# Sample cross-attention of a decoder trunk on column tiles: four tiles of 32 columns instead of one block of 64

**Trace summary.** The page is one execution under the profiler, slowest core; times in us unless marked ns, Lnnn a source line. Parts: engine busy times, 40 slices in busy tenths (PEclk is TensorE's granted clock), DMA queues, the critical chain, the costliest instruction groups (busy, mean ns, idle before and its releaser), DMA issues.

```text
span 4410.1 us, 69655 instructions; the slowest of 8 cores (4389.2 to 4410.1 us)
## 1 busy us (share of the span) xinstructions
PE 3968.4 (90%) x23224; PEld 2157.8 (49%) x23224; DVE 2119.0 (48%) x4111; ACT 1103.1 (25%) x2162; POOL 522.3 (12%) x855
## 2 busy tenths in 40 slices
PE   5999878978898899899998899889999899899997
PEld 3566443434455556555654444334444555554443
DVE  3433544642354545653454455553335565444444
ACT  2211221213331212323221211223223132332111
POOL 0000112311100112100010112211000012000000
PEclk9999989989999999999999999999999999999999
DMA  8366333457634233334343334446653333422543
GB/s 173 61 125 111 70 72 68 93 100 117 113 69 77 55 66 70 70 67 73 62 83 69 64 68 91 93 96 115 107 93 69 64 59 69 78 49 49 96 86 84
DMA packets 118733, 363.00 MB, mean 82 GB/s; under 512 B 14560, under 2 KB 31968, under 8 KB 110944
## 3 DMA queue, kind: packets, MB, share of 16 engines
q0 software_dynamic: 75888, 303.74, 39.8%
q1 hardware_dynamic: 42512, 54.81, 4.3%
HBM read 631.41 MB, written 24.24 MB: 149 GB/s over the span
## 4 chain that ended last, share of the span: by engine, by line
PE 79%; DVE 7%; DMA 6%; issue 4%; ACT 3%; POOLq 1%; SPq 0%; POOL 0%; DVEq 0%; ACTq 0%
PE ps L705 37%; PE ps L718 18%; PE ps L761 3%; PE ps L830 3%; PE ps L984 2%; PE ps L843 2%; PE ps L1098 2%; PE ps L890 2%; DVE hT L1461 2%; DMA nrs<-arena 2%; PE ps L781 2%; PE ps L692 1%; DMA arena<-arena 1%; DVE xT L1443 1%; POOLq L1996 1%
## 5 line engine op out<-in xcount | busy, mean ns | idle before, releaser
L705 PE MATMUL ps<-hT,fring 128*128 128x362 bf16 (+2 forms) x10240 | 1926.2, 347 | 86.5 <-DVE hT L1461 44.3
L705 PEld LDWEIGHTS ps<-hT,fring 128*128 128x128 bf16 x10240 | 1002.6, 99 | 931.5 <-issue 148.1
L1475 DVE TENSOR_TENSOR gT<-silu,ps 128x362 bf16<-128x362 f32 (+2 forms) x640 | 378.5, 594 | 1470.2 <-PE ps L705 1090.2
L1443 DVE SCALAR_TENSOR_TENSOR xT<-ps,xT 128x512 f32<-128x512 f32 (+3 forms) x1520 | 875.2, 595 | 280.0 <-PE ps L718 147.9
L718 PE MATMUL ps<-gT,fring 128*128 128x362 bf16 (+2 forms) x5120 | 969.3, 347 | 42.0 <-DVE xT L1443 31.5
L718 PEld LDWEIGHTS ps<-gT,fring 128*128 128x128 bf16 x5120 | 500.0, 99 | 467.8 <-issue 79.7
L1153 ACT ACTIVATE silu<-ps 128x362 f32<-128x362 f32 (+2 forms) x640 | 332.3, 522 | 1285.0 <-PE ps L705 1273.4
L1816 POOL DMA_DIRECT2D fring<-wf x384 | 207.0, 541 | 2414.0 <-PE ps L705 1608.2
L1461 DVE SCALAR_TENSOR_TENSOR hT<-xT,params_sb,rstd 128x512 bf16<-128x512 f32 (+1 forms) x320 | 191.8, 672 | 17.2 <-ACT rstd L1144 17.2
L843 PE MATMUL ps<-mring,hT 128*128 128x512 bf16 x512 | 125.9, 390 | 25.7 <-DMA mring<-wm 18.8
L830 PE MATMUL ps<-arena,mring 128*128 128x512 bf16 (+1 forms) x640 | 125.0, 349 | 20.3 <-DVE xT L1443 13.8
(11 more groups left out here) (163 smaller groups left out, 2613.4 us busy)
## 6 DMA issues: line engine op xcount, KB each, us to landing
fring<-wf POOLq DMA_DIRECT2D x384, 512.0 KB, 7.0
mring<-wm POOLq DMA_DIRECT2D x56, 1024.0 KB, 10.9
arena<-cmk POOLq DMA_DIRECT2D x32, 512.0 KB, 7.6
arena<-cmv POOLq DMA_DIRECT2D x32, 512.0 KB, 7.7
xT<-x SPq DMA_DIRECT2D x4, 2048.0 KB, 28.5
arena<-sret SPq DMA_DIRECT2D x32, 256.0 KB, 3.7
nrs<-arena SPq DMA_DIRECT2D x32, 256.0 KB, 3.8
y<-xT SPq DMA_DIRECT2D x8, 1024.0 KB, 4.3
```

The lines of the kernel that those rows point to most:

```text
L705: ins = pe.matmul(ps[:, 0:n], lhsT=wv[:, k, (fc % 2) * 128:(fc % 2 + 1) * 128], rhs=fhv(m, p, k, t), start=(k == 0), stop=(k == 7))
L1443: return dve.scalar_tensor_tensor(out=x, in0=ps, scalar=scale, in1=x, op0=ALU.mult, op1=ALU.add).then_inc(*up("dve_x", ("out", key), ("x", ...
L1475: dve.tensor_tensor(out=m.gT[:, fc, t0:t0 + n], in0=m.silu[i % 2][:, 0:n], in1=banks.of(key)[:, 0:n], op=ALU.mult).then_inc(*up("dve_ffn", ...
```

**Timings so far.**

| what | value |
|---|---|
| time, median of 3 runs | 4412.5 us (4407.04 to 4998.35) |
| the profiled execution: its own time | 4411.66 us |
| its span (slowest core, core 5) | 4410.1 us |
| spans of the 8 cores | 4389.2 to 4410.1 us, granted clock 0.959 to 0.962 |
| busy: PE / PEld / DVE / ACT / POOL | 3968.4 / 2157.8 / 2119.0 / 1103.1 / 522.3 us |
| chain that ended last, by engine | PE 79%, DVE 7%, DMA 6%, issue 4%, ACT 3% |

**Task.**

```python
def cross_attn(h, mem_k, mem_v, w_q, w_o):      # sample: b=128, l=4; per core b=16
    b, l, _ = h.shape
    q = (h @ w_q).reshape(b, l, CA_HEADS, CA_HEAD_DIM).astype(F32)     # 4 heads of 256
    s = jnp.einsum('blhd,bmhd->bhlm', q, mem_k.astype(F32)) * (CA_HEAD_DIM ** -0.5)
    p = jax.nn.softmax(s, axis=-1)                                     # over 256 memory tokens
    o = jnp.einsum('bhlm,bmhd->blhd', p, mem_v.astype(F32)).reshape(b, l, D_MODEL)
    return o.astype(h.dtype) @ w_o
```

**Change tried.** Four column tiles, pieces by tile, two buffers.

The 64 sample rows are spread over all 128 output partitions: sequence b = 4j + piece belongs to column tile j (partitions 32j to 32j+31), and its 4 tokens are rows 4 x piece to 4 x piece + 3 of that tile; rows 16 to 31 of a tile hold nothing. A weight block is now 32 columns wide, and successive matmuls go to tiles 0, 1, 2, 3 in turn. A piece holds one sequence for each tile, so the host packs the caches in another order. Queries and probabilities have a zeroed buffer each. The query spreading becomes a unit of its own ("sw"), which for heads 1 to 3 stands ahead of the softmax of the head before. Spreading takes four activations in place of one. Softmax, copies and transposes work on 128 partitions. The costs by which the list is woven are changed as well.

```diff
 def sample_attention(l):
-    out = []
+    out = [("sw", l, 0)]
     for h in range(4):
-        out += [("sk", l, h, i) for i in range(4)] + [("sx", l, h), ("sn", l, h), ("sp", l, h)] + [("sv", l, h, i) for i in range(4)] + [("st", l, h)]
+        out += [("sk", l, h, i) for i in range(4)] + [("sx", l, h)] + [("sw", l, h + 1)] * (h < 3) + [("sn", l, h), ("sp", l, h)]
+        out += [("sv", l, h, i) for i in range(4)] + [("st", l, h)]
...
-            ... "sk": 2200, ... "sv": 2200, ...
+            ... "sk": 1200, ... "sv": 1200, "sw": 300, ...
...
-    a.qs = L.take(1024); a.qm = L.take(2 * 1088 * 2); ...
+    a.qs = L.take(1024); a.qm = L.many(2, 2048); ...
...
         # TensorE, sk (sv is alike, with pm, V and qm[1])
-        qm = bfv(m, A.qm, 2, 1088)
+        qm = bfv(m, A.qm[0], 2, 16, 32)
...
-        for b4 in range(4):
-            b = 4 * piece + b4
-            for dh in range(2):
-                ins = pe.matmul(ps[0:64, 0:256], lhsT=qm[:, dh, b * 64:(b + 1) * 64], rhs=K[:, 2 * b4 + dh, :], start=(b == 0 and dh == 0), stop=(b == 15 and dh == 1))
+        for dh in range(2):
+            for j in range(4):
+                ins = pe.matmul(ps[32 * j:32 * j + 32, 0:256], lhsT=qm[:, dh, 4 * j + piece, :], rhs=K[:, 2 * j + dh, :],
+                                start=(piece == 0 and dh == 0), stop=(piece == 3 and dh == 1), tile_position=(0, 32 * j))
...
         # TensorE, sp (st is alike)
-            ins = pe.transpose(pv[:, mc * 64:(mc + 1) * 64], P[0:64, mc, :], m.identb[0:64, 0:64])
+            ins = pe.transpose(pv[:, mc * 128:(mc + 1) * 128], P[:, mc, :], m.identb[:])
...
         # ScalarE
-    def sk(l, h, piece):
+    def sw(l, h):
         A = lay_ca()
-        if piece == 0:
+        if h == 0:
             act.wait_ge(*at("q", l, 0, 2, 7))
             act.wait_ge(*at("zeros", "ca", l))
-            if h:
-                act.wait_ge(*at("in", ("svo", l, h - 1)))
-            spread = bfv(m, A.qm, 2 * 16, 68)[:, :, 0:4]
-            act.activation(out=spread, in_=bfv(m, A.qs, 8, 64)[:, 2 * h:2 * h + 2, :].rearrange("p c (b i) -> p (c b) i", b=16), func=AF.Copy).then_inc(
-                *up("act_mix", ("sample q spread", l, h)))
+        else:
+            act.wait_ge(*at("in", ("sks", l, h - 1)))
+        for b in range(4):
+            dst = bfv(m, A.qm[0], 8, 128)[:, :, 36 * b:36 * b + 4]
+            src = bfv(m, A.qs, 8, 64)[:, 2 * h:2 * h + 2, :].rearrange("p c (j x) -> p (c j) x", j=4)[:, :, 4 * b:4 * b + 4]
+            ins = act.activation(out=dst, in_=src, func=AF.Copy)
+        ins.then_inc(*up("act_mix", ("sample q spread", l, h)))
...
     def sp(l, h):
...
+        if h:
+            act.wait_ge(*at("in", ("svo", l, h - 1)))
         act.wait_ge(*at("in", key))
-        act.activation(out=spread, in_=banks.of(key)[:].bitcast(BF16)[:, 0:128].rearrange("p (c i) -> p c i", i=4), func=AF.Copy).then_inc(
-            *up("act_mix", ("out", key), ("sample P spread", l, h)))
+        for b in range(4):
+            dst = bfv(m, A.qm[1], 8, 128)[:, :, 36 * b:36 * b + 4]
+            src = banks.of(key)[:].bitcast(BF16)[:, 0:256].rearrange("p (g x) -> p g x", g=8)[:, :, 4 * b:4 * b + 4]
+            ins = act.activation(out=dst, in_=src, func=AF.Copy)
+        ins.then_inc(*up("act_mix", ("out", key), ("sample P spread", l, h)))
...
         # VectorE: maximum, scaling and the copy of the output on [:, ...] in place of [0:64, ...]
         # host
-        m["cmk"] = f(ck.transpose(0, 4, 1, 6, 2, 5, 3)).reshape(2, 4, 4, 128, 2048)
+        m["cmk"] = f(ck.transpose(0, 4, 2, 6, 1, 5, 3)).reshape(2, 4, 4, 128, 2048)
-        m["cmv"] = f(cv.transpose(0, 5, 1, 4, 2, 3, 6)).reshape(2, 4, 4, 128, 2048)
+        m["cmv"] = f(cv.transpose(0, 5, 2, 4, 1, 3, 6)).reshape(2, 4, 4, 128, 2048)
```

More of the change, by code:

```diff
@@ L351, in cost @@
             "ra": 6500, "rb": 7000, "rn": 1500, "sa": 6000, "sb": 5000, "sq": 2000, "so0": 2500, "so1": 4000, "so2": 1500, "so3": 1500, "ss": 2000,
-            "sc": 4500, "pt": 2500, "av": 3000, "sk": 2200, "sx": 3000, "sn": 1500, "sp": 2500, "sv": 2200, "st": 2000, "nrm": 1500}.get(kind, 300)
+            "sc": 4500, "pt": 2500, "av": 3000, "sk": 1200, "sx": 3000, "sn": 1500, "sp": 2500, "sv": 1200, "sw": 300, "st": 2000, "nrm": 1500}.get(kind, 300)
 def weave(f, x):
@@ L533, in lay_ca @@
     a.kT = L.take(4096); a.vm = L.take(4096); a.q = L.take(8192); a.P = L.many(2, 2048); a.pT = L.many(2, 2048); a.sm = L.many(2, 64)
-    a.qs = L.take(1024); a.qm = L.take(2 * 1088 * 2); a.pc = L.many(NPIECE, 4096); a.Ps = L.take(512); a.os = L.take(512); a.sms = L.take(64)
+    a.qs = L.take(1024); a.qm = L.many(2, 2048); a.pc = L.many(NPIECE, 4096); a.Ps = L.take(512); a.os = L.take(512); a.sms = L.take(64)
     return a
@@ L1057, in sv @@
         V = bfv(m, A.pc[i % NPIECE], 8, 256)
-        pm = bfv(m, A.qm, 2, 1088)
+        pm = bfv(m, A.qm[1], 2, 16, 32)
         ps = bank("m", ("svo", l, h), True) if piece == 0 else banks.of(("svo", l, h))
@@ L1062, in sv @@
             pe.wait_ge(*at("sample P spread", l, h))
[L1063 to L1066, removed]
+        for mc in range(2):
+            for j in range(4):
+                ins = pe.matmul(ps[32 * j:32 * j + 32, 0:256], lhsT=pm[:, mc, 4 * j + piece, :], rhs=V[:, 2 * j + mc, :],
+                                start=(piece == 0 and mc == 0), stop=(piece == 3 and mc == 1), tile_position=(0, 32 * j))
         ins.then_inc(*up("pe_mix", ("in", ("svo", l, h)), ("piece read", i)))
@@ L1080, in st_ @@
         for dh in range(2):
-            ins = pe.transpose(pv[:, dh * 64:(dh + 1) * 64], os_[0:64, dh, :], m.identb[0:64, 0:64])
+            ins = pe.transpose(pv[:, dh * 128:(dh + 1) * 128], os_[:, dh, :], m.identb[:])
         ins.then_inc(*up("pe_mix", ("in", ("sot", l, h))))
@@ L1103, in pe_program @@
            "sa": sa, "sb": sb, "so0": so0, "so1": so1, "so2": idle, "so3": so3, "ss": ss, "ca in": idle, "cq": cq, "sc": sc, "pt": pt, "av": av,
-           "sk": sk, "sx": sx, "sq": sq, "ret more": idle, "ret most": idle, "move": idle, "back": idle, "sn": idle, "nrm": idle, "sp": sp, "sv": sv, "st": st_, "co": co}
+           "sk": sk, "sx": sx, "sw": idle, "sq": sq, "ret more": idle, "ret most": idle, "move": idle, "back": idle, "sn": idle, "nrm": idle, "sp": sp, "sv": sv, "st": st_, "co": co}
     for i, u in enumerate(UNITS):
@@ L1387, in sx @@
         act.wait_ge(*at("sample bound", l, h))
-        act.activation(out=bfv(m, A.Ps, 256)[0:64, :], in_=banks.of(("sks", l, h))[0:64, 0:256], func=AF.Exp, scale=1.0 / 16,
-                       bias=sm[0:64, 1:2], accum_out=sm[0:64, 2:3]).then_inc(*up("act_mix", ("out", ("sks", l, h)), ("sample exp", l, h)))
+        act.activation(out=bfv(m, A.Ps, 256), in_=banks.of(("sks", l, h))[:, 0:256], func=AF.Exp, scale=1.0 / 16,
+                       bias=sm[:, 1:2], accum_out=sm[:, 2:3]).then_inc(*up("act_mix", ("out", ("sks", l, h)), ("sample exp", l, h)))
     def sp(l, h):
@@ L1402, in st_ @@
         act.wait_ge(*at("in", key))
-        act.activation(out=m.h[0][:, 2 * h:2 * h + 2, 1024:1088], in_=banks.of(key)[:].bitcast(BF16)[:, 0:128].rearrange("p (c t) -> p c t", c=2),
-                       func=AF.Copy).then_inc(*up("act_mix", ("out", key), ("sample attended", l, h)))
+        src = banks.of(key)[:].bitcast(BF16)[:, 0:256].rearrange("p (c j x) -> p c j x", c=2, j=4)[:, :, :, 0:16]
+        act.activation(out=m.h[0][:, 2 * h:2 * h + 2, 1024:1088].rearrange("p c (j x) -> p c j x", j=4), in_=src, func=AF.Copy).then_inc(*up("act_mix", ("out", key), ("sample attended", l, h)))
     run = {"start": start, "nsq": nsq, "nh": idle, "nsum": nsum, "up": ffn_up, "down": idle, "msq": msq, "msum": msum, "mk": mk, "mv": mv,
@@ L1408, in act_program @@
            "sa": idle, "sb": sb, "so0": so0, "so1": idle, "so2": idle, "so3": so3, "ss": idle, "ca in": ca_in, "cq": cq, "sc": sc, "pt": pt, "av": av,
-           "sk": sk, "sx": sx, "sn": idle, "nrm": idle, "sp": sp, "sv": idle, "st": st_, "co": idle}
+           "sk": idle, "sw": sw, "sx": sx, "sn": idle, "nrm": idle, "sp": sp, "sv": idle, "st": st_, "co": idle}
     for i, u in enumerate(UNITS):
@@ L1761, in sx @@
         dve.wait_ge(*at("in", key))
-        dve.tensor_reduce(out=sm[0:64, 0:1], in_=banks.of(key)[0:64, 0:256], axis=AX.X, op=ALU.max, negate=True).then_inc(*up("dve_mix", ("sample top", l, h)))
+        dve.tensor_reduce(out=sm[:, 0:1], in_=banks.of(key)[:, 0:256], axis=AX.X, op=ALU.max, negate=True).then_inc(*up("dve_mix", ("sample top", l, h)))
         dve.wait_ge(*at("sample top", l, h))
-        dve.tensor_scalar(out=sm[0:64, 1:2], in0=sm[0:64, 0:1], scalar1=1.0 / 16, scalar2=None, op0=ALU.mult).then_inc(*up("dve_mix", ("sample bound", l, h)))
+        dve.tensor_scalar(out=sm[:, 1:2], in0=sm[:, 0:1], scalar1=1.0 / 16, scalar2=None, op0=ALU.mult).then_inc(*up("dve_mix", ("sample bound", l, h)))
     def sn(l, h):
@@ L1770, in sn @@
         dve.wait_ge(*at("sample exp", l, h))
```

(12 more changed lines are left out.)

**Effect.** New time over old: 1.0048, so close to no change.

The changed kernel is slower than the kernel before by a ratio of 1.0048 (95% interval 1.0031 to 1.0066), about 4433 us against about 4412 us; the forecast was 4378 us. (On this chip some executions leave the cores of one die at a lower clock; the medians of single calls contain such executions, so ratios and profiled executions are used here.) The profiled execution took 4429.81 us with a span of 4428.2 us on core 3; the spans of the eight cores are 4391.6 to 4428.2 us, the granted clock 0.953 to 0.958, against 0.959 to 0.962 before.

The account below looks back on a forecast made before the run. The prediction took TensorE to bound the kernel where the change acts. From 4412 us it took 31 (tiles) and 12 (query wait), added 6 (activations) and 3 (loads): 4378 us, 8 times in 10 between 4348 and 4412.

Parts of the forecast that it names:

- A piece of eight matmuls at 0.50 us instead of 0.99 us: TensorE, 64 cache pieces: column tiles partly overlap, so each piece takes 0.50 us, not 0.99 us; 31 us saved.
- The wait for the spread queries: TensorE's 24.7 us idle for spread queries: spreading a whole softmax earlier saves 12 us; part reappears at another unit.
- Four activations in place of one: Spreading the probabilities, on the path: three more activations of about 0.25 us for each of 8 heads add 6 us.
- The loads of the pieces: TensorE's waits for piece loads, 0.7 and 1.7 us before, may grow as pieces are read faster; 3 us added.
- The sum: Whole kernel: 4412 - 31 - 12 + 6 + 3 = 4378 us.
- The strongest other side: TensorE pieces: no tile overlap plus array-shape changes make a piece 1.3 us, costing 19 us; kernel 4428 us.

**Why the prediction was wrong.**

The main cause of the measured outcome is the new unit's place in the order. The spreading of the queries, which does nothing on TensorE, was made a unit of the one list that all engines walk, and it counts when the sample's units are dealt out between the prompt's. That pushed pieces of the cache (the keys or the values of four sequences for one head, eight matmuls) together at the end of the prompt's attention, and their three buffers could not be refilled in time. TensorE's waits for pieces went from 2.4 to 57.7 us and its waits for the scaled probabilities from 9.7 to 22.8 us. With that place alone put back, and all else as changed, the kernel took 0.9927 of the time of the one before instead of 1.0048: 4377.07 us, with 19.6 us and 8.2 us of these waits. With the whole order put back it took 0.9919. The new order laid on the untouched kernel cost 0.72% (0.48 to 0.96%). The changed costs by which the list is woven are the smaller part: put back alone they gave 1.0001, and with the old place they made no difference (0.9927 against 0.9919).

Point by point:

- **A piece of eight matmuls at 0.50 us instead of 0.99 us, 31 us saved.** Right in kind, too small in size: a piece took 0.34 us from its start to that of the next unit (3249.23 to 3249.57 in the trace), so 64 of them saved about 42 us. TensorE was busy 40.6 us less; the two groups of pieces show 47.7 us less, but there the ends of matmuls overlap the next unit. The Trainium skill (TensorE: Matmul & The Clock Gate, Part 3: Packing small matmuls — row/col tiling) reports a measured speedup of 2.38 times for three column tiles of 32 with 512 columns. The trace agrees in kind, with 0.99 / 0.34 = 2.9 times for four tiles with 256 columns.
- **The wait for the spread queries, 12 of 24.7 us saved.** It fell to 5.3 us, 19.4 us less. In the order of before it was 8.9 us, and the prompt's transposes waited 5.4 us longer there, as the forecast had said that part of it would turn up at another unit.
- **Four activations in place of one, 6 us more.** Mis-sized: four took 0.47 us together where one took 0.28 us (each shows about 0.2 us, but they overlap), so 0.2 us for each head and under 2 us in all.
- **The loads of the pieces, 3 us more.** This is the step that failed. It started from the old waits of 0.7 and 1.7 us and asked only what faster pieces do to them. In the order of before that cost 20.8 us (2.4 to 23.2 us), already seven times the term; in the order that the change really has, 55.3 us. The diff showed that order: a new entry in the unit list and new costs. The forecast has no term for either, and so none for the longer wait for the scaled probabilities (9.7 to 22.8 us).
- **The sum, 4378 us.** The kernel with the order put back took 4376.56 and 4375.98 us. That is partly luck. In the profiled execution of the first, TensorE was busy 40.9 us less and waited 15.8 us less for the queries; less 20.8 us of waits for pieces and 5.4 us at the prompt's transposes, that makes 30.5 us. The measured gain was 35 us, the rest being small differences in other waits. The forecast of 34 us came from gains and a wait for loads that were all smaller. The errors cancelled.
- **The strongest other side, tiles that do not overlap and a cost for changing the array's shape, 4428 us.** The time came out there, but not the mechanism: the tiles do overlap. The Trainium skill (TensorEngine Tiling (Array Packing), Key Properties) says that changing the tiling mode drains TensorE; here the trace shows no cost of it beside what the pieces cost before. An FFN unit ahead of a piece takes 3.55 us to it with tiles (3254.81 to 3258.36) and the same 3.55 us without, in the kernel before:

```profile
3210.90 3.62 PE L705 MATMUL ps<-hT,fring 128*128 128x512 bf16 x16
3214.45 1.06 PE L1066 MATMUL ps<-arena 128*64 128x256 bf16 x8
```

The clock made the waits dearer. In the stretch in which TensorE idled for 15.82 us the granted clock fell (0.64 over 3270 to 3285), and the next FFN unit ran at the lower of the two levels (columns: stretch, its length, busy us and counts of PE, PEld, DVE, ACT and POOL, granted clock, DMA share, GB/s):

```profile
3255.00:3266.00 11.00, 9.02 (x78) 4.61 (x80) 7.25 (x11) 1.12 (x3) 0.58 (x2) 1.00 0.57 97
3270.00:3285.00 15.00, 0.00 (x0) 0.00 (x0) 0.69 (x1) 0.00 (x0) 1.58 (x3) 0.64 0.70 112
3286.00:3292.00 6.00, 6.00 (x24) 2.17 (x17) 1.03 (x4) 3.73 (x5) 0.53 (x1) 0.57 1.05 190
3294.00:3297.00 3.00, 3.00 (x16) 1.27 (x13) 0.00 (x0) 0.60 (x1) 0.53 (x1) 1.00 0.12 11
```

From 1.00 (2.4 GHz) the clock went to 0.57, near 1.2 GHz, and in the stretch from 3294 us it was 1.00 again; the 16 matmuls of 128 x 512 behind the wait took 6.01 us instead of 3.63 us, so this wait cost its length and about 2.4 us more. On core 3 the stretch from 990 to 1260 us was granted 0.89, against 0.92 on the same core before.

**What to carry to other kernels.**

When a kernel's engines walk one host-made list, any new entry or changed weight in it is a change to the schedule, and it has to be priced apart from the work it comes with: walk the list and look at how the consumers of a small ring of buffers stand against each other. A unit that does nothing on the bounding engine should take no place that was meant for one that does: here that place was worth 1.2% with the new costs and 0.8% with the old. And when work on the bounding engine shrinks, ask what had been hidden under it: here the loads of the pieces took back 21 of 57 us (40.9 of work and 15.8 of waiting) even in the good order.

**What was not expected of the hardware.**

Four column tiles of 32 cost 0.34 us for eight matmuls of 256 columns, about 43 ns each. Each weight load is shown at about 96 ns in the median, yet eight of them take 0.12 us together, so the loads for different tiles overlap too. The weight loads of one piece:

```profile
3249.23 0.12 PEld L1066 LDWEIGHTS ps<-arena 128*32 128x32 bf16 x8 [0.42 <-issue]
```

The engine that issues the DMAs stood still for 8 to 15 us a few times in an execution (six times before, seven times in the changed kernel, six with the new unit's place put back) with nothing shown as the releaser: 9.65 us up to 3279.19 and 13.43 us up to 1202.56 in the changed kernel, both ahead of a load of a piece, and 9.38 us up to 3232.05 before, ahead of a load of FFN weights. With the place put back the longest two, 14.87 and 13.30 us, are also ahead of loads of pieces, and yet no piece is waited for longer than 3.3 us on that core; in the changed kernel TensorE waited 15.82 us and 6.92 us behind the two named. What these pauses are was not tried and stays open.
